# Seven block products for eight in three quarters of the first network's second feed-forward product

### Which function is being tuned?

```python
for l in range(DEPTH):                       # DEPTH = 2
    ...                                      # attention branches o_a, o_b, o_c
    x = x + jnp.concatenate([o_a, o_b, o_c], axis=-1) @ w_out[l]
    hf = rmsnorm(x, g_mlp[l])
    x = x + jnp.square(jax.nn.relu(hf @ w_ff1[l])) @ w_ff2[l]
return rmsnorm(x, g_final)
```

### Which lines change?

The hidden columns are taken in four quarters for two halves. In the first three quarters the second product pairs its eight k tiles into four pairs and computes each 2x2 block product (256 tokens by 256 hidden, 256 hidden by two times 512 columns) with seven block products for eight, in Winograd's form; the last quarter keeps the plain product. Per pair, GpSimd makes four sums of the weight tiles in place in the ring (`combine`) and four sums of the activations (`sum`), and after the products the shared terms are spread over `x` by GpSimd (`early`, `late`) while VectorE adds the others. The chunks of `w_ff2` come in another order, so that a chunk of a pair's four tiles precedes chunks with the unsummed tiles, and `a_u` holds seven blocks of 256 tokens per pair, high and low. Moving operands stay 512 columns wide.

```diff
--- before.py
+++ after.py
@@ -89,13 +89,26 @@
 
+def seven_tiles(row0, pairs):
+    tile = lambda k, n: (row0 + k, 1, n * BANK, BANK)
+    sums = [tile(2 * q + k, n) for q in range(pairs) for k, n in ((0, 1), (0, 0), (1, 0), (1, 1))]
+    plain = [tile(2 * q + k, k) for a in range(0, pairs, 2) for k in (0, 1) for q in (a, a + 1)]
+    return sums + plain + [tile(2 * q + 1, 0) for q in range(pairs)]
+QUARTERS, PAIRS = 4, 4
+SEVEN = QUARTERS - 1
+A_QUARTER, B_HALF = D_FF // QUARTERS, D_FF2 // 2
 A_WEIGHTS = [
     ("w_in", chunks_of(DM, I_IN, col0=A_RQ) + chunks_of(DM, A_RQ) + chunks_of(DM, A_IN - A_RQ, col0=A_RQ + I_IN)),
     ("w_uq", chunks_of(Q_RANK, MLA_H * MLA_QK)),
     ("w_ukv", chunks_of(KV_RANK, MLA_H * (MLA_NOPE + MLA_V))), ("w_out", chunks_of(DM, DM)),
-    ("w_ff1", chunks_of(DM, A_HALF)), ("w_ff2", chunks_of(A_HALF, DM)),
-    ("w_ff1", chunks_of(DM, A_HALF, col0=A_HALF)), ("w_ff2", chunks_of(A_HALF, DM, row0=A_HALF // P)),
+    *[part for i in range(SEVEN)
+      for part in (("w_ff1", chunks_of(DM, A_QUARTER, col0=i * A_QUARTER)),
+                   ("w_ff2", seven_tiles(2 * PAIRS * i, PAIRS)))],
+    ("w_ff1", chunks_of(DM, A_QUARTER, col0=SEVEN * A_QUARTER)),
+    ("w_ff2", chunks_of(A_QUARTER, DM, row0=2 * PAIRS * SEVEN)),
 ]
 B_WEIGHTS = [
     ("w_in_zab", chunks_of(DM, B_ZAB)), ("w_in_conv", chunks_of(DM, GDN_QKV, width=3 * P)),
...
@@ -228,11 +250,15 @@
         if buf is None:
             buf = ctx.enter_context(core.tile(name + "whl", [P, 2, 2, CHUNK], F32R, side="right"))
         self.buf = buf
+        self.order, self.sum_at, self.sums = {}, {}, None
         core.used += n_chunks
+    def tiles_of(self, j):
+        return self.order.get(j, range(self.plan[j][1]))
 
     def part(self, j, half, k):
         w = self.plan[j][3]
-        return self.buf[:, j % 2, half, k * w:(k + 1) * w]
+        return self.buf[:, (self.first + j) % 2, half, k * w:(k + 1) * w]
 
     def make_hi(self, act, j):
         if not j < self.n:
@@ -241,7 +267,9 @@
         if self.first + j >= 2:
             act.wait_ge(self.c.chunk_used, self.first + j - 1)
         src, g, row = self.c.chunk(self.first + j), self.gain.get(j), self.plan[j][0]
-        for k in range(self.plan[j][1]):
+        for i, k in enumerate(self.tiles_of(j)):
+            if j in self.sum_at:
+                act.wait_ge(self.sums, self.sum_at[j] + i + 1)
             if g is None:
                 self.c.nc.scalar.copy(self.part(j, 0, k), src[:, k, :]).then_inc(self.hi_made, 1)
             else:
@@ -252,8 +280,8 @@
         if not j < self.n:
             return
         src, g, row = self.c.chunk(self.first + j), self.gain.get(j), self.plan[j][0]
-        for k in range(self.plan[j][1]):
-            dve.wait_ge(self.hi_made, self.tiles[j] + k + 1)
+        for i, k in enumerate(self.tiles_of(j)):
+            dve.wait_ge(self.hi_made, self.tiles[j] + i + 1)
             if g is None:
                 self.c.nc.vector.tensor_tensor(self.part(j, 1, k), src[:, k, :], self.part(j, 0, k).bitcast(F32),
...
@@ -1973,10 +2001,29 @@
 
 
 
-    def __init__(self, c, w, j0, i, F, hl, u, r, y, sems, free):
+    def __init__(self, c, w, j0, i, F, hl, u, r, y, sems, free, spread):
         self.c, self.w, self.j0, self.base, self.F, self.hl = c, w, j0, i * F, F, hl
-        self.u, self.r, self.y, self.free, self.n_group = u, r, y, free, i * F // 4
+        self.u, self.r, self.y, self.free, self.n_group, self.spread = u, r, y, free, i * F // 4, spread
         self.filled, self.relu_done, self.squared, self.his, self.los = sems
+    def relu(self, act, g, b):
+        f = 4 * g + b
+        if b == 3:
+            act.wait_ge(self.c.chunk_used, self.w.first + self.j0 + 2 * g + 2)
+        else:
+            act.wait_ge(self.filled, 3 * (self.n_group + g) + b + 1)
+        if self.base + f >= 4:
+            act.wait_ge(self.squared, self.base + f - 3)
+        if f < 4:
+            self.spread(act, (6, 6, 10, 14)[f])
+        self.c.nc.scalar.activation(self.r[:, f % 4, :], self.c.banks(f % 8), ACT.Relu).then_inc(self.relu_done, 1)
+    def square(self, dve, f):
+        dve.wait_ge(self.relu_done, self.base + f + 1)
+        if f < 2:
+            self.spread(dve, 6)
+        self.c.nc.vector.tensor_tensor(self.y[:, f % 4, :], self.c.banks(f % 8), self.r[:, f % 4, :],
+                                       ALU.mult).then_inc(self.squared, 1)
 
     def tensor(self, pe, norm=None):
...
+class PairedReluSquared(ReluSquared):
+    def __init__(self, c, w, j0, i, F, hl, u, s, r, y, sems, free, spread):
+        super().__init__(c, w, j0, i, F, hl, u, r, y, sems[0:3] + sems[4:6], free, spread)
+        self.s, self.sums = s, sems[3]
+        self.pair0 = i * F // 2
+    def sources(self, q):
+        f = 2 * q
+        return ((slice(A11, A12), self.y[:, f % 4, 0:HALF].unsqueeze(1)),
+                (slice(A12, S1), self.y[:, (f + 1) % 4, :].rearrange("p (a n) -> p a n", a=2)),
+                (slice(S1, S4 + 1), self.s[:, q % 2]))
+    def sum(self, pool, q):
+        f, n = 2 * q, self.pair0 + q
+        y0, y1 = self.y[:, f % 4, :], self.y[:, (f + 1) % 4, :]
+        s = lambda k: self.s[:, q % 2, k - S1, :]
+        if n >= 2:
+            pool.wait_ge(self.los, 3 * (n - 1))
+        pool.wait_ge(self.squared, self.base + f + 2)
+        tt = self.c.nc.gpsimd.tensor_tensor
+        tt(s(S1), y0[:, HALF:], y1[:, HALF:], ALU.add).then_inc(self.sums, 1)
+        tt(s(S3), y0[:, 0:HALF], y0[:, HALF:], ALU.subtract).then_inc(self.sums, 1)
+        pool.wait_ge(self.sums, 4 * n + 1)
+        tt(s(S2), s(S1), y0[:, 0:HALF], ALU.subtract).then_inc(self.sums, 1)
+        pool.wait_ge(self.sums, 4 * n + 3)
+        tt(s(S4), y1[:, 0:HALF], s(S2), ALU.subtract).then_inc(self.sums, 1)
+    def high_part(self, act, q, part):
+        n = self.pair0 + q
+        to, src = self.sources(q)[part]
+        if part == 2:
+            act.wait_ge(self.sums, 4 * (n + 1))
+        else:
+            act.wait_ge(self.squared, self.base + 2 * q + part + 1)
+        self.c.nc.scalar.copy(self.u[:, q, 0, to, :], src).then_inc(self.his, 1)
+    def low_part(self, dve, q, part):
+        to, src = self.sources(q)[part]
+        dve.wait_ge(self.his, 3 * (self.pair0 + q) + part + 1)
+        self.c.nc.vector.tensor_tensor(self.u[:, q, 1, to, :], src, self.u[:, q, 0, to, :].bitcast(F32),
+                                       ALU.subtract).then_inc(self.los, 1)
+    def scalar(self, act):
+        for g in range(self.F // 4):
+            j, q = self.j0 + 2 * g, 2 * g
+            self.w.make_hi(act, j + 2)
+            for b in range(4):
+                self.relu(act, g, b)
+                if b == 2:
+                    self.high_part(act, q, 0)
+                    self.high_part(act, q, 1)
+            self.high_part(act, q, 2)
+            self.w.make_hi(act, j + 3)
+            for part in range(3):
+                self.high_part(act, q + 1, part)
+    def vector(self, dve):
+        for g in range(self.F // 4):
+            j, q = self.j0 + 2 * g, 2 * g
+            self.w.make_lo(dve, j + 2)
+            for b in range(4):
+                if self.pair0 + q >= 2 and b % 2 == 0:
+                    dve.wait_ge(self.los, 3 * (self.pair0 + q + b // 2 - 1))
+                self.square(dve, 4 * g + b)
+                if b == 2:
+                    self.low_part(dve, q, 0)
+                    self.low_part(dve, q, 1)
+            self.low_part(dve, q, 2)
+            self.w.make_lo(dve, j + 3)
+            for part in range(3):
+                self.low_part(dve, q + 1, part)
...
+class SevenProducts:
+    P7, P4, P5, P6 = 0, 2, 4, 6
+    P3, P1, P2 = P5, P6, P6
+    T1, T2, T4, T3 = range(4)
+    FILLED, ADDED, KEPT, POOLED = 11, 12, 4, 14
+    def __init__(self, c, w, j0, i, u, x, p6, p1, p67, sems, u_los, free, squared):
+        self.c, self.w, self.j0, self.i, self.u, self.x = c, w, j0, i, u, x
+        self.p6, self.p1, self.p67 = p6, p1, p67
+        self.filled, self.added, self.sums, self.kept, self.pooled = sems
+        self.u_los, self.free, self.squared = u_los, free, squared
+        for q in range(PAIRS):
+            w.order[j0 + q] = (self.T3, self.T1, self.T2, self.T4)
+            w.sum_at[j0 + q] = 4 * (PAIRS * i + q)
+        w.sums = self.sums
+    def of(self, a, b, m):
+        return self.x[:, 2 * a + m, b * BANK:(b + 1) * BANK]
+    def bank(self, at, m):
+        return self.c.ps[:, at + m, :]
+    def combine(self, pool, q):
+        i = self.w.first + self.j0 + q
+        n = 4 * (PAIRS * self.i + q)
+        self.c.wait_chunk(pool, i)
+        chunk = self.c.chunk(i)
+        part = lambda k: chunk[:, k, :]
+        tt = self.c.nc.gpsimd.tensor_tensor
+        tt(part(self.T3), part(3), part(0), ALU.subtract).then_inc(self.sums, 1)
+        pool.wait_ge(self.sums, n + 1)
+        tt(part(self.T1), part(0), part(1), ALU.subtract).then_inc(self.sums, 1)
+        pool.wait_ge(self.sums, n + 2)
```

(216 more changed lines are left out.)

8 lines of the change are left out of this document (4 added, 4 removed).

### What did one profiled run look like?

One profiled execution on the slowest core, in us unless ns is written; L12 is line 12 of the kernel. 1 busy time (PEld: TensorE's weight loads), 2 busy tenths in 40 slices (PEclk: granted clock), 3 DMA queues, 4 the chain that ended last, 5 costly groups with the idle time before them and its releaser, 6 DMA issues. The chain is left out here.

```text
span 3150.0 us, 48082 instructions
## 1 busy us (share of the span) xinstructions
PE 3061.4 (97%) x19172; PEld 2605.8 (83%) x19172; DVE 1808.8 (57%) x3220; ACT 1292.5 (41%) x2673; POOL 402.1 (13%) x398
## 2 busy tenths in 40 slices
PE   8999999999999999999999999999999999999997
PEld 6878888887878888888888888888888878888886
DVE  4885533435965434357566467474576665574655
ACT  4445432434355423244373343232643743332325
POOL 1031000001031000002113302010003034010010
PEclk9999999999999999999999999999999999999999
DMA  4111232222201222322100122223232000222221
GB/s 177 57 54 41 82 105 94 94 88 85 84 1 68 96 105 94 114 87 90 66 1 2 44 87 97 96 92 110 80 102 81 1 2 29 87 97 97 93 95 61
DMA packets 37292, 239.36 MB, mean 76 GB/s; under 512 B 4432, under 2 KB 5200, under 8 KB 15056
## 3 DMA queue, kind: packets, MB, share of 16 engines
q1 hardware_dynamic: 36080, 233.58, 21.7%
q10 hardware_dynamic: 992, 2.73, 0.3%
HBM read 234.19 MB, written 2.10 MB: 75 GB/s over the span
## 5 line engine op out<-in xcount | busy, mean ns | idle before, releaser
L278 PE MATMUL ps<-b_hl,bff_whl 128*128 128x512 f32 (+1 forms) x840 | 313.6, 373 | 0.0
L279 PE MATMUL ps<-b_hl,bff_whl 128*128 128x512 f32 (+1 forms) x840 | 313.2, 373 | 0.0
L280 PE MATMUL ps<-b_hl,bff_whl 128*128 128x512 f32 (+1 forms) x840 | 313.2, 373 | 0.0
L261 DVE SCALAR_TENSOR_TENSOR bff_whl<-ring,b_cols,bff_whl 128x512 fp32r<-128x512 f32 (+3 forms) x288 | 194.7, 737 | 186.3 <-ACT bff_whl L248 186.1
L248 ACT ACTIVATE bff_whl<-ring,b_cols 128x512 fp32r<-128x512 f32 (+3 forms) x288 | 173.4, 674 | 168.7 <-PE ps L280 168.7
L278 PE MATMUL ps<-a_hl,aff_whl 128*128 128x512 f32 (+1 forms) x648 | 238.9, 369 | 0.0
L279 PE MATMUL ps<-a_hl,aff_whl 128*128 128x512 f32 (+1 forms) x648 | 238.5, 368 | 0.0
L280 PE MATMUL ps<-a_hl,aff_whl 128*128 128x512 f32 (+1 forms) x648 | 238.5, 368 | 0.0
L258 DVE TENSOR_TENSOR aff_whl<-ring,aff_whl 128x512 fp32r<-128x512 f32 x160 | 99.8, 686 | 216.5 <-ACT aff_whl L246 216.4
L278 PE MATMUL ps<-aff_whl,a_hl 128*128 128x512 f32 (+5 forms) x544 | 204.9, 377 | 4.5 <-DVE a_hl L689 2.2
L279 PE MATMUL ps<-aff_whl,a_hl 128*128 128x512 f32 (+5 forms) x544 | 202.3, 372 | 0.0
(11 more groups left out here) (508 smaller groups left out, 7231.9 us busy)
## 6 DMA issues: line engine op xcount, KB each, us to landing
ring<-in_a_w_ff SPq DMA_DIRECT2D x64, 1024.0 KB, 4.7
ring<-in_b_w_up SPq DMA_DIRECT2D x32, 1024.0 KB, 4.8
ring<-in_a_w_in SPq DMA_DIRECT2D x16, 1024.0 KB, 4.7
ring<-in_b_w_down SPq DMA_DIRECT2D x16, 1024.0 KB, 4.8
ring<-in_b_w_in_att SPq DMA_DIRECT2D x12, 1024.0 KB, 4.7
ring<-in_b_w_up SPq DMA_DIRECT2D x16, 768.0 KB, 4.1
ring<-in_b_w_in_conv SPq DMA_DIRECT2D x12, 768.0 KB, 4.2
ring<-in_a_w_out SPq DMA_DIRECT2D x8, 1024.0 KB, 4.9
```

Source lines behind the costliest of these rows:

```text
L261: self.c.nc.vector.scalar_tensor_tensor(out=self.part(j, 1, k), in0=src[:, k, :], scalar=g[:, row + k:row + k + 1], in1=self.part(j, 0, k) ...
L278: nc.tensor.matmul(bank, sh, mh, start=start, stop=False)
L279: nc.tensor.matmul(bank, sh, ml, start=False, stop=False)
L280: return nc.tensor.matmul(bank, sl, mh, start=False, stop=stop)
```

### What were the times without the change?

| what | value |
|---|---|
| time, median of 3 runs | 3152.94 us (3152.62 to 3154.08) |
| profiled execution: span | 3150.0 us, 48082 instructions |
| TensorE matmul busy | 3061.4 us, 97% of the span |
| VectorE busy | 1808.8 us, 57% |
| ScalarE busy | 1292.5 us, 41% |
| GpSimd busy | 402.1 us, 13% |
| granted TensorE clock, mean | 0.996 of full speed |

### What did the forecast say?

TensorE was taken to bound the stage without a gap. Of 32.5 us saved by fewer matmuls, 18 us of waits were given back, leaving 14.5 us: 3138 us, 8 times in 10 between 3119 and 3160 us.

### Did it help?

Change in run time: +1.1%.

The kernel became slower: 3187.16 us (median of four runs, 3186.86 to 3187.4) against 3152.78 us beside it, ratio 1.0109, 95% interval 1.0097 to 1.0122. The forecast was 3138 us, between 3119 and 3160 us.

A forecast was written before the change was run, and what follows sets the result against it.

The forecast's parts named there:

- The saving: Second product, first three quarters of both layers: 144 matmuls fewer at 0.226 us each, 32.5 us, all on the path.
- GpSimd's load: Per paired quarter, 30 instructions of 128x512 and 16 of 128x256 on GpSimd: 50 to 62 us, within the quarter's 82 us.
- The chain: Second and third quarters: GpSimd's late spreads and sums delay ScalarE's splits in program order; 3 us of TensorE waiting in each.
- The wait at a quarter's end: VectorE waits for six early spreads before splitting the next quarter's first chunk: about 1 us, six times.
- The way to the slower side: Every GpSimd instruction takes 1.67 us; waits grow to 47 us in all, kernel near 3167 us; slower given 0.18.

### Why was the prediction wrong?

The main cause: GpSimd's additions and VectorE's weight splits both read two operands from SBUF, and where they overlap both are slowed, the split of a 128x512 tile from 0.69 to 1.78 us and the addition from 1.29 to 1.62 us. The slowed additions end late too, and splits that stand behind them in program order start late. TensorE then waits for split weights and lost about 63 us over both layers by the starts of its matmuls, while the matmuls left out are worth 32.5 us; the kernel went from 3152.8 to 3187.2 us.

- **The saving was right.** It was put at 144 matmuls of 0.226 us, 32.5 us, by the distance of their starts and not by their modelled 0.39 us. With GpSimd's sums and spreads replaced by short fills that read nothing, the kernel took 3124.4 us, ratio 0.9903 (0.9888 to 0.9918) to the kernel before: 30 us of the 32.5 us, without a wait in the second and third quarters.
- **GpSimd's load was right, its effect on others was left out.** It was put at 50 to 62 us a quarter, and measured 60.9 us in the second. But the waits were computed with splits of 0.62 and 0.69 us, read from a stretch of the kernel before in which GpSimd did nothing. That is the step that failed: beside GpSimd's 128x512 additions a split took 1.78 us. With idle GpSimd additions of 128x256 put into the kernel before, the same splits took 1.12 us in the mean; and VectorE's work in a quarter of the change was 70 us, for 49 us with fills (constants written, nothing read) on GpSimd in place of the additions. The GPSIMD Engine Reference of the Trainium skill, section Specifications, names this contention for VectorE instructions with two SBUF inputs, and these runs agree.
- **The chain was named rightly and sized too small.** Late spreads, weight sums, activation sums, then a split held back in program order: 3 us of waiting were forecast in each second and third quarter, and 10.7 us came (92.3 us for 81.6). Both parts count. With fills at about GpSimd's real pace, and VectorE not slowed, the kernel took 3157.0 us: some 33 us more than with short fills, by lateness alone. The other 30 us, up to 3187 us, are VectorE's slowed splits. This parting is rough: the fills match GpSimd's pace only within some per cent, and 1 us of GpSimd in a quarter was worth about 4 us of the kernel there.
- **The first quarter was forecast without a wait, and lost 9 us.** It has no spreads ahead of it, so lateness at that pace gave it nothing, but its splits collide with the weight sums: 94.1 us, and 84.8 us with fills at about GpSimd's real pace in their place.
- **The wait at a quarter's end was forecast at 1 us and was 0.4 us** (0.65 us from one matmul's start to the next, for 0.226). A term that hardly mattered.
- **The way to the slower side was the right one, and too cheap.** It raised every GpSimd instruction to the contended 1.67 us, 8 us of waiting in a second or third quarter and 2.5 us at a quarter's end, and came to 3167 us, 20 us short. Lateness was not what it lacked: with fills at about GpSimd's real pace a second quarter lost 6.4 us (88.0 for 81.6). It left VectorE's instructions at the price that they have alone, and the first quarter without a wait.

Splitting the next weight chunk ahead of the activations that wait for GpSimd gained 11.6 us (3175.6 us), and narrowing only the spreads to 8 columns gained 32 us (3155.1 us). A kernel without spreads on GpSimd, in which VectorE adds the products out of PSUM, the weight sums wait for the splits that they would hit, and no urgent split or addition stands behind a late sum, took 3135.0 us, ratio 0.9936 (0.9921 to 0.9951) to the kernel before: seven products for eight do pay, with 20 us less on GpSimd a quarter.

### What carries over to other kernels?

Work moved to an idle engine isn't free when it shares a path with a busy one: price the neighbours' instructions by rows in which both engines run, and if the trace has none, time an idle copy of the new work in the old kernel first. VectorE's additions and squares with an operand in PSUM ran beside GpSimd at full pace here (0.69 us), so additions out of PSUM are the ones to leave on VectorE. In an in-order engine, put what the critical engine needs next ahead of what waits for the slowest helper: that and the spacing of the sums took a kernel from 3190.7 to 3135.0 us here, with the same work.

### What did the runs show of the hardware beyond that?

- The two engines took turns, one split to one addition. Where GpSimd summed weights beside VectorE's splits in the first quarter, three splits in a row started 1.70 us apart, and so did the additions. Alone, a split starts 0.60 us after the one before it (four in 2.5 us), and an addition 1.24 to 1.37 us after the one before it. The Trainium skill, SBUF — State Buffer, section SBUF: two separate sides, describes the shared ports as an exclusive lock held for the whole instruction, behind which the other engine fully blocks. The trace agrees in the turns; but a split and an addition together took 0.1 to 0.3 us less than the two one behind the other would (1.84 to 1.97 us), and why is open.
- One instruction of VectorE with a single SBUF tensor input was slowed too: a scaling of 128x1024 in fp32, 0.75 us alone, took 1.77 us beside a weight sum, once in each layer.
- GpSimd's fills, which read nothing, did not slow VectorE: 0.69 us a split in every run with them.
- A long wait cost TensorE more than its length. Stretches around one wait in the change (third figure from the right: granted clock):

```profile
490.00:492.00 2.00, 0.03 (x1) 0.00 (x0) 1.09 (x1) 2.00 (x4) 2.00 (x3) 1.00 0.00 0
492.00:494.00 2.00, 0.46 (x1) 0.49 (x2) 2.00 (x3) 1.79 (x4) 1.89 (x2) 0.81 0.00 0
494.00:496.00 2.00, 2.00 (x6) 1.54 (x6) 2.00 (x5) 2.00 (x4) 0.00 (x0) 0.50 0.00 0
```

After 3.5 us without a matmul the granted clock was 0.50 (1.2 GHz), and six matmuls in a row started 0.43 us apart for 0.226, 1.2 us more, before it rose to full speed again. After a wait of 2.5 us in the first quarter the starts were at full pace at once in the first layer, and slow for seven matmuls in the second.
